# Gate and up products of two branches placed between the steps of the delta net

## The diff under test

For the pool and MoBA branches, the gate products and the up products of four output tiles leave the merge loop for each group of two head pairs of the delta net. They stand there as pieces: whole units ahead of the k products, quarter units in the levels, and in the recurrence one k tile (three products) behind each head pair's products. Their sum is held in a new buffer S. The merge loop keeps the third gate and the delta net's up projection. The loops over groups and tiles are written out, and the weight stream is put in the new order. Beside that, the table of job positions in the routing is computed by five shifted adds in place of a 32x32 comparison table (1024 columns of constants less), and in the expert layer VectorE copies the fourth gathered tile ahead of the last two output tiles.

```diff
+S_AT = 11116
+FILL_UNITS = 10
+DN_UNITS = 8
+DN_AT = 8
+TAIL_AT = DN_AT + 2 * (DN_UNITS + FILL_UNITS)
...
+                def gate_tile(it, n, b, k):
+
+                    s = gate_slot(it, n, b)
+                    if k == 0:
+                        pe.wait_ge(split_full[s], 1).then_inc(split_full[s], -1)
+                        take(b)
+                    last = prod3(ps[:, b, :], w_hi[:, s, k * P:(k + 1) * P], w_lo[:, s, k * P:(k + 1) * P],
+                                 h_hi[:, k, :], h_lo[:, k, :], k == 0, k == KT - 1)
+                    if k == KT - 1:
+                        last.then_inc(gate_act, 1)
+
+                def gate_part(it, n, b, q):
+
+                    for k in (2 * q, 2 * q + 1):
+                        gate_tile(it, n, b, k)
+
+                def up_tile(it, n, b, k):
+
+                    s = up_slot(it, n)
+                    if n % 2 == 0 and k == 0:
+                        pe.wait_ge(split_full[s], 1).then_inc(split_full[s], -1)
+                    if k == 2 * b:
+                        take(b)
+                    c = (n % 2) * HALF + k * P
+                    last = prod3(ps[:, b, :], w_hi[:, s, c:c + P], w_lo[:, s, c:c + P],
+                                 B_hi[:, k, :], B_lo[:, k, :], k == 2 * b, k == 2 * b + 1)
+                    if k == 2 * b + 1:
+                        last.then_inc(up_dve, 1)
+
+                def up_part(it, n, b):
+
+                    for k in (2 * b, 2 * b + 1):
+                        up_tile(it, n, b, k)
+
+                def recurrence_tile(it, n, half, g):
+
+                    if n == NC - 1:
+                        up_tile(it, 2, half, 2 * half + g)
+                    else:
+                        k = 4 + 4 * n + 2 * half + g
+                        gate_tile(it, 2 + k // 16, k // 8 % 2, k % 8)
...
+                for it in range(PAIRS // 2):
                     for u in range(2):
-                        unit(u, u, h_hi, h_lo).then_inc(split_free[u], 1)
+                        s = dn_slot(it, u)
+                        unit(s, u, h_hi, h_lo).then_inc(split_free[s], 1)
                     for g in range(2):
                         b = 2 + 3 * g
                         pe.wait_ge(dve_pe, 1).then_inc(dve_pe, -1)
@@ -700,7 +766,7 @@
                         mm(ps[:, b + 1, :], C[:, C_VB:C_VB + P], flat(E2[g]), start=True, stop=True).then_inc(to_act, 1)
                     for g in range(2):
                         for u in range(2 if g == 0 else 0, 4):
-                            unit(u, u % 2, h_hi, h_lo).then_inc(to_dve if u < 3 else to_act, 1)
+                            unit(dn_slot(it, u), u % 2, h_hi, h_lo).then_inc(to_dve if u < 3 else to_act, 1)
                     for g in range(2):
                         for u in range(2):
                             pe.wait_ge(act_pe, 1).then_inc(act_pe, -1)
@@ -711,6 +777,9 @@
                         for n in range(NC):
                             last = both(lambda q: ps[q, g, cs(n)], lambda q: Vv[g][q, cs(n)], lambda q: id64[q, :], CH)
                         last.then_inc(to_dve, 1)
+                    for b in range(2):
+                        for q in range(4):
+                            gate_part(it, 0, b, q)
                     for g in range(2):
                         b = 2 + 3 * g
                         pe.wait_ge(dve_pe, 1).then_inc(dve_pe, -1)
@@ -719,11 +788,15 @@
                             both(lambda q: ps[q, b + 1, cs(n)], lambda q: Kt[g][q, cs(n)], lambda q: Qt[g][q, cs(n)], CH)
                             last = both(lambda q: ps[q, b + 2, cs(n)], lambda q: Kt[g][q, cs(n)], lambda q: id64[q, :], CH)
                         last.then_inc(to_dve, 1)
+                    for q in range(4):
+                        gate_part(it, 1, 0, q)
                     for g in range(2):
                         pe.wait_ge(dve_pe, 1).then_inc(dve_pe, -1)
                         for n in range(NC):
                             last = both(lambda q: ps[q, 2 + 3 * g, cs(n)], lambda q: A_[g][q, n, :], lambda q: id64[q, :], CH)
                         last.then_inc(to_dve, 1)
+                    for q in range(2):
+                        gate_part(it, 1, 1, q)
                     for l in range(1, LEVELS):
                         for g in range(2):
                             pe.wait_ge(dve_pe, 1).then_inc(dve_pe, -1)
@@ -731,6 +804,10 @@
                                 last = both(lambda q: ps[q, 2 + 3 * g, cs(n)], lambda q: MT[g][q, n, :],
                                             lambda q: XX[g][q, n, :], CH)
                             last.then_inc(to_act, 1)
+                        if l < 3:
+                            gate_part(it, 1, 1, l + 1)
+                        else:
+                            up_part(it, (l - 3) // 2, (l - 3) % 2)
                         for g in range(2):
                             if l == 1:
                                 pe.wait_ge(dve_pe, 1).then_inc(dve_pe, -1)
@@ -744,12 +821,15 @@
                                 last = both(lambda q: ps[q, 4 + 3 * g, cs(n)], lambda q: P1[g][q, n, :],
                                             lambda q: XT[g][q, n, :], CH)
                             last.then_inc(to_dve, 1)
+                    up_part(it, 1, 1)
                     for g in range(2):
                         pe.wait_ge(dve_pe, 1).then_inc(dve_pe, -1)
                         for n in range(NC):
                             both(lambda q: ps[q, 2 + 3 * g, cs(n)], lambda q: XT[g][q, n, :], lambda q: vb[g][q, n, :], CH)
                             last = both(lambda q: ps[q, 3 + 3 * g, cs(n)], lambda q: kg[g][q, n, :], lambda q: XT[g][q, n, :], CH)
                         last.then_inc(to_act, 1)
+                    for q in range(2):
+                        gate_part(it, 2, 0, q)
                     for n in range(NC):
                         for g in range(2):
                             b = 2 + 3 * g
@@ -759,11 +839,15 @@
                                 pe.wait_ge(dve_pe, 1).then_inc(dve_pe, -1)
                             both(lambda q: ps[q, b, 0:CH], lambda q: wT[g][q, n, :], lambda q: St[g][q, :], CH).then_inc(to_dve, 1)
                             both(lambda q: ps[q, b + 1, 0:CH], lambda q: Qt[g][q, cs(n)], lambda q: St[g][q, :], CH).then_inc(to_dve, 1)
+                            recurrence_tile(it, n, 0, g)
                         for g in range(2):
                             b = 2 + 3 * g
                             pe.wait_ge(dve_pe, 1).then_inc(dve_pe, -1)
                             both(lambda q: ps[q, b + 2, 0:CH], lambda q: kd[g][q, n, :], lambda q: vn[g][q, :], CH).then_inc(to_dve, 1)
                             both(lambda q: ps[q, b, 0:CH], lambda q: aq[g][q, n, :], lambda q: vn[g][q, :], CH).then_inc(to_dve, 1)
+                            recurrence_tile(it, n, 1, g)
+                    for b in range(2):
+                        up_part(it, 3, b)
                     for g in range(2):
                         pe.wait_ge(dve_pe, 1).then_inc(dve_pe, -1)
                     for g in range(2):
@@ -771,19 +855,25 @@
                         for n in range(NC):
                             last = both(lambda q: ps[q, 2 + 3 * g, cs(n)], lambda q: oo[g][q, n, :], lambda q: id64[q, :], CH)
                         last.then_inc(to_dve, 1)
-                    for g in range(2):
+
+                for b in range(2, 4):
+                    pe.sem_inc(acc_free[b], 1)
+                for n in range(KT):
+                    h = n % 2
+                    unit(tail_slot(n // 2, 2 * h), h, h_hi, h_lo).then_inc(to_act, 1)
+                    if n == 0:
                         pe.wait_ge(dve_pe, 1).then_inc(dve_pe, -1)
-
-                with pe.Fori(0, KT):
-                    for s in range(3):
-                        unit(s, s % 2, h_hi, h_lo).then_inc(to_act, 1)
-                    pe.wait_ge(split_full[3], 1).then_inc(split_full[3], -1)
-                    pe.wait_ge(dve_pe, 1).then_inc(dve_pe, -1)
-                    for br, (k0, k1) in enumerate(((0, 2), (2, 4), (4, 8))):
-                        for k in range(k0, k1):
-                            last = prod3(ps[:, 2 + br, :], w_hi[:, 3, k * P:(k + 1) * P], w_lo[:, 3, k * P:(k + 1) * P],
-                                         B_hi[:, k, :], B_lo[:, k, :], k == k0, k == k1 - 1)
+                    s = tail_slot(n // 2, 1)
+                    if h == 0:
+                        pe.wait_ge(split_full[s], 1).then_inc(split_full[s], -1)
+                    take(2 + h)
+                    for k in range(4):
+                        c = h * HALF + k * P
+                        last = prod3(ps[:, 2 + h, :], w_hi[:, s, c:c + P], w_lo[:, s, c:c + P],
+                                     B_hi[:, 4 + k, :], B_lo[:, 4 + k, :], k == 0, k == 3)
                     last.then_inc(to_dve, 1)
+                for b in range(2, 4):
+                    take(b)
...
+                def gate_out(it, n, b):
+
```

(131 more changed lines are left out.)

6 lines of the change are left out of this document (removed).

## The computation

```python
h = rmsnorm(x, mix_norm_g[layer])
proj = h @ w_in[layer]                      # pool, MoBA, delta-net inputs, and 3 gates of 1024
gates = sigmoid(proj[..., OFF_GATE:]).reshape(B, S, 3, D)
y_pool = pool_mixer(p_in, ...) @ w_up_pool[layer]            # 256 -> 1024
y_moba = moba_attention(mq, mk, mv) @ w_up_moba[layer]       # 256 -> 1024
y_dn = deltanet_mixer(dn_qkv, dn_b, dn_a, dn_z, ...) @ w_up_dn[layer]   # 512 -> 1024
merged = gates[:, :, 0] * y_pool + gates[:, :, 1] * y_moba + gates[:, :, 2] * y_dn
x = x + merged @ w_out[layer]
# then cross-attention, and a dense SwiGLU (layer 0) or a top-2-of-8 expert SwiGLU (layer 1)
```

## Baseline

| what | value |
|---|---|
| measured time | 3302.32 us (3298.97 to 3305.68, 2 runs) |
| the profiled execution's own time | 3300.7 us |
| its span | 3298.9 us, mean granted clock 0.878 |
| TensorE (PE) busy | 2669.5 us, 81% |
| VectorE (DVE) busy | 1442.4 us, 44% |
| ScalarE (ACT) busy | 964.6 us, 29% |
| GpSimd (POOL) busy | 697.5 us, 21% |
| read from HBM | 264.26 MB |

### One profiled run, no edit

The page is one execution under the profiler, slowest core; times in us unless marked ns, Lnnn a source line. Parts: engine busy times, 40 slices in busy tenths (PEclk is TensorE's granted clock), DMA queues, the critical chain, the costliest instruction groups (busy, mean ns, idle before and its releaser), DMA issues. The chain is left out here.

```text
span 3298.9 us, 54191 instructions
## 1 busy us (share of the span) xinstructions
PE 2669.5 (81%) x17712; PEld 2132.6 (65%) x17712; DVE 1442.4 (44%) x2143; ACT 964.6 (29%) x1407; POOL 697.5 (21%) x498
## 2 busy tenths in 40 slices
PE   3677576998658999966775769986689999999997
PEld 2436565786436878744465657864468888888885
DVE  3237464224432202132364642144236666666664
ACT  2222131222313313221220302223124444444452
POOL 1101020343212434311010203432112221111220
PEclk8878687999879999987886879998769999999998
DMA  3101010222201222211010102221004555554551
GB/s 128 39 10 43 3 52 2 83 92 76 68 26 58 96 83 96 72 56 39 13 40 2 52 2 87 91 77 64 26 26 153 193 192 181 163 175 163 184 192 71
DMA packets 72212, 269.53 MB, mean 82 GB/s; under 512 B 8224, under 2 KB 8480, under 8 KB 71328
## 3 DMA queue, kind: packets, MB, share of 16 engines
q1 hardware_dynamic: 71680, 264.29, 24.1%
q10 hardware_dynamic: 288, 2.10, 0.2%
HBM read 264.26 MB, written 2.10 MB: 81 GB/s over the span
## 5 line engine op out<-in xcount | busy, mean ns | idle before, releaser
L405 POOL TENSOR_TENSOR w_lo<-raw,w_hi 128x1024 fp32r<-128x1024 f32 x230 | 554.9, 2413 | 1856.3 <-POOLq L404 1856.3
L959 ACT ACTIVATE w_hi<-raw 128x1024 fp32r<-128x1024 f32 x490 | 511.4, 1058 | 752.4 <-ACTq L958 751.7
L464 PE MATMUL ps<-h_hi,w_lo 128*128 128x512 f32 x1152 | 476.7, 414 | 81.2 <-PEq L474 46.0
L465 PE MATMUL ps<-h_lo,w_hi 128*128 128x512 f32 x1152 | 469.6, 408 | 0.0
L466 PE MATMUL ps<-h_hi,w_hi 128*128 128x512 f32 x1152 | 466.4, 405 | 0.0
L1576 DVE TENSOR_TENSOR w_lo<-raw,w_hi 128x1024 fp32r<-128x1024 f32 x260 | 347.4, 1336 | 87.1 <-DVEq L1575 86.8
L603 PE MATMUL ps<-AR 64*64 64x64 f32 x4992 | 234.3, 252 | 131.8 <-PEq L729 50.9
L497 PE MATMUL ps<-B_lo,w_hi 128*128 128x320 f32 x1232 | 332.4, 345 | 0.2 <-issue 0.2
L464 PEld LDWEIGHTS ps<-h_hi,w_lo 128*128 128x128 f32 x1152 | 225.5, 196 | 156.0 <-issue 102.3
L603 PEld LDWEIGHTS ps<-AR 64*64 64x64 f32 x4992 | 213.2, 163 | 147.1 <-issue 145.6
L496 PE MATMUL ps<-B_lo,w_lo 128*128 128x160 f32 x1232 | 299.5, 243 | 0.0
(11 more groups left out here) (358 smaller groups left out, 4303.0 us busy)
## 6 DMA issues: line engine op xcount, KB each, us to landing
raw<-wst SPq DMA_DIRECT2D x490, 512.0 KB, 3.3
C<-cst SPq DMA_DIRECT2D x1, 2285.5 KB, 9.1
X<-x_t SPq DMA_DIRECT2D x1, 2048.0 KB, 14.9
AR<-mem_t ACTq DMA_DIRECT2D x2, 1024.0 KB, 5.2
out_t<-AR SPq DMA_DIRECT2D x1, 2048.0 KB, 6.3
wsmall<-wsm SPq DMA_DIRECT2D x1, 448.0 KB, 14.8
tD<-pos SPq DMA_DIRECT2D x1, 256.0 KB, 10.3
vecs<-vec SPq DMA_DIRECT2D x1, 99.0 KB, 14.7
```

Source lines behind the costliest of these rows:

```text
L405: nc.gpsimd.tensor_tensor(w_lo[:, s, :], raw[:, s, :], w_hi[:, s, :].bitcast(F32), ALU.subtract).then_inc(pool_own, 1)
L464: mm(acc, wlo, xhi, start=start, stop=False)
L465: mm(acc, whi, xlo, start=False, stop=False)
L959: nc.scalar.activation(w_hi[:, s, :], raw[:, s, :], ACT.Copy).then_inc(to[s], 1)
```

## Expected

TensorE was taken to bound the merge loop, and to wait on VectorE and ScalarE in the delta net. Each layer gains 116 - 38 = 78 us, both 156; 3302 - 156 - 9 - 3 = 3134 us, range 3085 to 3200.

## Timing with the edit

Faster: a run takes 3.2% less time than it did.

The changed kernel takes 3197.59 us (3197.50 to 3197.68, 2 runs) against 3302.32 us before: a ratio of 0.9683 with a 95% interval of 0.9641 to 0.9725. On a second chip it took 3195.59 us against 3309.62 us, a ratio of 0.9662 (0.9635 to 0.9689). So about 105 us are gained; the forecast was 168 us.

A forecast was written before the change was run, and what follows sets the result against it.

The forecast's parts named there:

- The way through the merge loop: Merge loop behind the delta net: 60 of 96 products leave each of 8 tiles, 116 us less per layer with slow clock.
- the 5 us of slow clock: Head of the merge loop: about 5 us of slow clock saved, beside 111 us for the products taken out.
- 19 us per group for the fill: Delta net: 240 products returned per group, 55 us of TensorE, lengthen each group by only 19 us, 38 per layer.
- The fill ahead of the k products: 7.50 us gap gets 48 products (11 us): +4, of which 2 come back as k products start at full clock.
- The recurrence: Delta net step of 4.45 us, set by VectorE: pieces and small products make 3.8 us and fit if the clock rises.
- The solve: Five levels of the delta net: 1.4 us pieces stand mid-level while the 1.68 us wait is at the head, +7 us.
- a term of 2 us for edges: Delta net group: +2 us for other edges, beside the terms named for gaps, levels and merges.
- The merges at the group's end: End of each delta net group: two merges on VectorE add +4 us.
- the fill behind the k products: Delta net: the 1.32 us gap behind the k products gets 5.5 us of fill, +4 us.
- Experts: Expert layer: the earlier copy of the fourth gathered tile eats into 21.2 us of waits at first products, saving 9 us.
- The shorter constants: Constants cut by the change: 3 us saved.
- The strongest way to the other side: Delta net: half clock and late weights cost each group 110 us, 208 us more, 3510 us; slower by over 2%: 0.02.

## Looking back

### Why the prediction was right or wrong

The forecast was 3134 us (3085 to 3200); measured were 3197.59 us. The direction was right, the gain of 105 us was 63 us below the forecast, and the time lies at the range's upper end, 2.4 us inside it. That it lies inside is luck: a gain that the forecast did not name, 22 to 29 us by its own run, made up for part of the fill's cost.

**The cause of the gain.** In each layer 480 products left a merge loop in which TensorE was always busy, and went into the delta net, where it had idle time. The way through the merge loop became 121.2 us shorter per layer, forecast 116. Of this the 480 products at 0.231 us are 111 us, as forecast; the 5 us of slow clock beside them were not measured by themselves, and 8.7 us of the 121.2 went away when two dropped waits of TensorE were put back. The groups of head pairs became 39.8 us longer each, and the way from a first group to the next 10.2 us shorter: 121.2 + 10.2 - 2 x 39.8 = 51.8 us per layer. The total number of products and TensorE's busy time did not change (2670 and 2678 us), the idle time did. Leaving 360 of the 384 recurrence fill products out of the changed kernel, 84 us of TensorE, saved only 27 to 34 us, so the recurrence hides 60 to 68% of them; leaving out 54 of the 60 products per group in the solve and at the products of U and w behind it (50 us) saved 43 to 49 us, so next to nothing is hidden there.

**The step that failed: 19 us per group for the fill, where it was 39.8.** The forecast laid pieces of the moved products (the fill) into TensorE's gaps by their lengths. Over four groups this missed 83 us; the ways between and behind the groups gave 31 us more than forecast, and 12 us of small terms did not come: 64 us together, against the 63 us measured. It missed in these terms:

- *The fill ahead of the k products, forecast +2 us, was +8.3.* The gap of 7.5 us existed, but the first 5.03 us of it went to a wait: the V transposes were in PSUM banks 0 and 1, which the fill's accumulators need, and VectorE had yet to read them. The products behind the idle time also ran at half clock at first (0.43 us apart in place of 0.235). With the V transposes in banks 4 and 7 the stage fell from 14.7 to 7.3 us and the kernel to 3165.19 us, 32 to 39 us less. This is about half of what the forecast was short of. The Trainium skill, in "PSUM — Partial Sum Buffer", section "Summary: rules for kernel authors", has for reading PSUM while matmuls run: "Target a **different bank**". What both engines in one bank at once would do, no run here shows, as the kernel keeps them apart by semaphores; the traces show what that costs a fill in the same bank, 5.03 us of waiting, and that none is left with banks 4 and 7.
- *The recurrence, forecast 0, was +6.7 us.* Four pieces and 32 small products were summed to 3.8 us, below VectorE's 4.45 us. Measured is 5.09 us, without idle time on TensorE. What was left out is the change between the 64x64 products and the 128x128 ones: 0.35 us for each piece, measured in the solve, where one lone product lengthened a level by 0.58 us and five more by 1.18 us. With it, 3.8 + 4 x 0.35 = 5.2 us. With two products per piece the undisturbed step was 4.45 us again, which confirms that TensorE had become the limiter. In layer 0 single steps took 7 to 10 us, where TensorE had stopped for 1.4 to 2.2 us and ran at half clock behind it; its recurrences took 48.6 and 46.8 us, those of layer 1, without such a stop and at a granted clock of 1.00, 41.7 and 41.1 us.
- *The solve, forecast +7, was +12.8 us, and U and w behind it another +4.4.* That the pieces would be wholly on the path was right: each level went from 7.82 to 9.58 us, which is the 1.4 us of the piece and the 0.35 us for the change. The forecast's 7 us held the five pieces alone; the 12 products ahead of the first level (2.8 us) were not in it. Some levels took 11.08 us, with the piece at half clock (0.43 us per product). And one instruction of VectorE behind A's transpose took 2.67 us in place of 0.69, in all four groups, while GpSimd split a weight unit; before, GpSimd did nothing there. When the fill around it was left out, GpSimd's split stayed, and so did the 1.9 us. That the overlap is the cause was not tested by moving the split. The 18 products at U and w (4.2 us) were left to a term of 2 us for edges and were not hidden.
- *The merges at the group's end, forecast +4, were +5.2; the fill behind the k products, forecast +4, was +2.2.* At the group's end the fill too starts 4.79 us late, for a bank that VectorE reads only behind the recurrence; no run gave it another bank.

**What the forecast did not see, in the other direction.** The change drops two waits of TensorE for the delta net's output at each group's end and writes the loops out. The next products start at once and at full clock. With the waits put back alone the kernel took 3225.32 us, 22 to 29 us more and above the forecast's range. Without this the forecast would have missed by 85 to 92 us. It stood in the diff.

**The small terms.** Experts: forecast 9 us, but the wait ahead of their first products grew from 21.2 to 22.8 us, and the way from the job table to the final norm fell by 3.1 us only. The shorter constants: 3 us forecast; the first conv copy of the delta net came at 246.1 us in the profiled execution and at 243.7 us in one of the same kernel on another chip, against 244.6 us before, so neither a gain nor a loss is shown. Another 3.2 us were lost between layer 1's output product and the job table (276.0 against 279.2 us). They do not come from the rewritten job positions, whose stretch became shorter (9.06 us in place of 9.62), but from the routing's products ahead of them: 27.0 us in place of 23.7, at a mean granted clock of 0.53 in place of 0.64. Why the clock was lower there stays open. None of these terms was tried by itself.

**The strongest way to the other side** had the clock at half and the weights late. Neither came about as a rule: the clock in the delta net rose (0.58 to 0.90 in the first recurrence; with nearly all of the fill there left out it fell to 0.50 again), and in layer 0's timeline no fill waits for a split weight. The Trainium skill, in "TensorE: Matmul & The Clock Gate", section "What's actually happening", says that "the default state is throttled, and activity releases the throttle". The rise agrees with it; the half-clock stretches behind the stalls show that it was not released at once.

### What to carry to other kernels

Before laying work into a gap of an engine, list what the filling instructions themselves need: an accumulator bank that something else still holds takes the gap away, and here the products behind the idle time also ran slow. Price a piece with the cost of changing between product kinds, measured from a pair of kernels that differ in one piece, and compare the sum with the next engine's time per step; many small pieces pay that cost many times. Ask which helper engines the moved work brings along, here GpSimd's split of the weights, and what runs beside them. Read the diff for dropped waits as well: they can be worth as much as the terms that the change is named for.

### What the runs showed of the hardware

- Changing from 64x64 small products to 128x128x512 ones and back cost 0.35 us at full clock: a level of the solve took 7.82 us with no large product in it, 8.40 with one and 9.58 with six, so 0.58 us for the first and 0.235 us for each further one.
- A VectorE instruction on 128x512 elements took 2.65 to 2.67 us in place of 0.69 in each of the four groups when GpSimd split a weight unit (2.55 to 2.67 us) at the same time. It reads two operands from SBUF (`AR<-C,AR`); the one ahead of it, which had begun before GpSimd's, kept its 0.69 us.
- TensorE stopped for 2.2 to 3 us in the middle of its stream with no wait in the profile (2.24 us at 421 us and 2.16 us at 634 us in the changed kernel, 2.97 us with two products per piece). Before the change such stops are there too (2.16 and 3.12 us, in steps of 5.11 and 6.95 us among steps of 4.45). In the changed kernel a transfer of 0.02 MB on the instruction queue starts 0.1 and 0.5 us ahead of the two stops, and another one, at 615.5 us, has no stop behind it; that they are the cause was not shown.
- Behind such a stop the clock was at half for about 7 us in the changed kernel, and for over 20 us with two products per piece, though TensorE's busy time was 5.00 us in each 5 us of that stretch. The small 64x64 products and the 128x128 ones took turns there.
- The written-out loops seem to have brought about 3 us per group end: with TensorE's waits back the way between groups took 23.0 us against 26.1 us before. In the kernel before, VectorE stood idle for 3.37 us between the last instruction of a group and the first of the next, and TensorE's first product came 4.3 us behind that last instruction, against 0.6 us with the loops written out and the waits back. No run changed the loops alone.
